# Two value units in four parts each, and an earlier split of the second half's x, in an eight-core hybrid layer

## The diff under test

Two things are changed, and the spreading of the filler with them.

First, the split of the second half's x. It goes to `hh` and `hl`, which the first half's feed-forward network has left by then, and it is spread over the units k4 to v5 on ACT (`X_HIGH`) and k5 to v6 on DVE (`X_LOW`), one slice of 128 features per unit. In the second half `xh`, `xl` and `hh`, `hl` have changed roles (`xs_hi`, `xs_lo`, `mids_hi`, `mids_lo`), and so have the addresses that the tail reuses. ACT also runs its part of stage G of chunks 0 and 4 ahead of the last SiLU of the k/v group before it.

Second, v6 and v7 are computed in four parts of six matmuls, and PE runs one part behind each of the stages tk, kk, KS, xp1 (v6) and up1, xp2, up2, xp3 (v7) of chunk 4. v5 is still whole and still ahead of stage G on PE. The convolution of v6 is made in two steps, behind up1 and xp2, that of v7 behind up3 and xp4. The other pieces are spread over the stages after these, with chunk weights of 1, 1, 1 and 0.85.

```diff
+V_PARTS = 4
+CONV_STEPS = ((0, 1, 2), (3, 4))
+X_HIGH = [("k", 4), ("k", 5)] + [("v", j) for j in range(6)]
+X_LOW = [("k", 5), ("k", 6)] + [("v", j) for j in (1, 2, 3, 4, 5, 6)]
-CHUNK_WEIGHTS = (1.15, 1, 1, 0.85)
+CHUNK_WEIGHTS = (1, 1, 1, 0.85)
-    fill.update(spread_over(mid[:-KEPT], range(NCH, 2 * NCH), LATE_ROOM, CHUNK_WEIGHTS, late_cost))
+    first = [(NCH, s) for s in STAGES[:1 + V_PARTS * (LATE - 1)]]
+    fill.update(spread_over(mid[len(first):-KEPT], range(NCH, 2 * NCH), LATE_ROOM, CHUNK_WEIGHTS, late_cost, first))
+    for place, piece in zip(first, mid):
+        fill[place] = [piece]
+        xs_hi, xs_lo, mids_hi, mids_lo = (xh, hh), (xl, hl), (hh, xh), (hl, xl)
+        XH_AT, XL_AT, HH_AT, HL_AT = HH_AT, HL_AT, XH_AT, XL_AT
...
# ACT, k/v units
-                    if p == 0 and at == ("v", HEADS - 1):
-                        act.wait_ge(acc_done, u.u + 1)
-                        for k in range(DT):
-                            act.wait_ge(x_in[1][k // (DT // 2)], 16)
-                            A(xh[:, k, :], h[:, k, :], ACT.Copy, scale=vecs[:, V_N1 + k:V_N1 + k + 1]).then_inc(nm["hi"], 1)
+                    if p == 0 and at in X_HIGH:
+                        k = X_HIGH.index(at)
+                        act.wait_ge(acc_done, ffn[0][-1].u + 1)
+                        act.wait_ge(x_in[1][k // (DT // 2)], 16)
+                        A(hh[:, k, :], h[:, k, :], ACT.Copy, scale=vecs[:, V_N1 + k:V_N1 + k + 1]).then_inc(nm["hi"], 1)
+                    if u is kv[p][-1]:
+                        stage(NCH * p, "G")
...
# DVE, k/v units
-                    if at == ("v", HEADS - 1) and p == 0:
-                        for k in range(DT):
-                            low(2, k, V_N1)
+                    if p == 0 and at in X_LOW:
+                        low(2, X_LOW.index(at), V_N1)
...
# DVE, chunks 4 to 7
                     stage(c, s)
+                    for u, n in value_steps.get((c, s), ()):
+                        conv(u, CONV_STEPS[n])
...
# PE
+            def value_part(u, s, a, z_):
...
+                if s == 0:
+                    pe.wait_ge(*lo_done(n))
+                    bank_free(u)
+                for k in range(s * DT // V_PARTS, (s + 1) * DT // V_PARTS):
+                    MM(o, hi[:, k, :], a[:, k, :], start=(k == 0), stop=False)
+                    MM(o, hi[:, k, :], z_[:, k, :], start=False, stop=False)
+                    last = MM(o, lo[:, k, :], a[:, k, :], start=False, stop=(k == DT - 1))
+                if s == V_PARTS - 1:
+                    last.then_inc(acc_done, 1)
```

More of the change, by code:

```diff
@@ L124, in bare @@
         out += [(plan.unit(kind, 0, b), None) for b in range(NB)]
-    mid += [(plan.unit("v", 1, hd, 0, [DT]), 0) for hd in range(HEADS - LATE, HEADS)]
+    for hd in range(HEADS - LATE, HEADS):
+        x = plan.unit("v", 1, hd, 0, [DT])
+        mid += [(x, j) for j in range(V_PARTS if hd > HEADS - LATE else 1)]
     bare(mid, "hT")
@@ L153, in late_cost, with spread_over @@
     return LATE_US.get(piece[0].kind, 1.72)
-def spread_over(pieces, chunks, stages, chunk_weights, cost=cost):
+def spread_over(pieces, chunks, stages, chunk_weights, cost=cost, skip=()):
     places = [(c, s) for c in chunks for s in STAGES]
     weights = [w * stages.get(s[:2], 1) for w in chunk_weights for s in STAGES]
+    weights = [0 if place in skip else w for place, w in zip(places, weights)]
     out, done, took, reached = {}, 0, 0.0, 0.0
@@ L359, in build @@
         for u, _s in mid:
-            if u.kind in ("v", "q"):
+            if u.kind in ("v", "q") and u not in conv_index:
                 conv_index[u] = len(conv_index)
@@ L505, in slot_width @@
             return u.kts[s] * (P if u.kts[s] != KPS else BLK)
+        value_steps = {}
+        for at, (u, j) in enumerate(mid[:len(first)]):
+            if j == V_PARTS - 1:
+                for n in range(len(CONV_STEPS)):
+                    value_steps.setdefault((NCH, STAGES[at + 1 + n]), []).append((u, n))
         block = ctx.enter_context(nc.Block())
@@ L763, in mid_piece @@
             def mid_piece(u, s):
+                if u.kind == "v" and u is not mid[0][0]:
+                    if s == 0:
+                        ahead(u.slots[0])
+                    return
                 if s is not None:
@@ L824, in _ @@
                 for s in STAGES:
[L825 removed]
+                    if c % NCH or s != "G":
+                        stage(c, s)
                     for u, _s in fill[c, s]:
@@ L831, in _ @@
                 for s in STAGES:
-                    stage(c, s)
+                    if c % NCH or s != "G":
+                        stage(c, s)
+                    for u, n in value_steps.get((c, s), ()):
+                        if n == len(CONV_STEPS) - 1:
+                            act.wait_ge(cv["done"], conv_index[u] + 1)
+                            A(vf[:, u.i, :], vf[:, u.i, :], ACT.Silu).then_inc(cv["silu"], 1)
                     for u, part in behind:
@@ L1021, in l2_scale @@
+                if TAPS in steps_of:
+                    STT(dst, src[:, 0:n], vecs[:, tap:tap + 1], part, mult, add).then_inc(cv["done"], 1)
             def l2_scale(batch, t):
```

66 lines of the change are left out of this document (38 added, 28 removed).

## The program it belongs to

```
h = h + 1/2 * SwiGLU_1(RMSNorm(h))
n = RMSNorm(h);  q|k|v|gates = n @ W_in
q, k, v = silu(conv4(q|k|v));  q, k = l2norm(q), l2norm(k)
per chunk:  A = strict(beta * k k^T * decay) + I
            u, w = A^-1 [v*beta | k*beta*exp(g)]
            o = (q exp(g)) S + (q k^T * decay)(u - w S);  S = S*g_last + k_dec^T (u - w S)
y_A = (rmsnorm(o) * silu(g_out)) @ W_a
y_B = (gelu(u) * (W_s LN(gelu(v)) + b)) @ W_b
h = h + (sigmoid(g_A) y_A + sigmoid(g_B) y_B) @ W_out
h = h + 1/2 * SwiGLU_2(RMSNorm(h));  out = RMSNorm(h)
```

## Where the time went without the edit

| | |
|---|---|
| median of 3 runs | 1438.87 us (1412.19, 1438.87, 1502.11) |
| the profiled execution | 1414.05 us |
| its span on the slowest core (core 7) | 1412.2 us |
| spans of the 8 cores | 1401.6 to 1412.2 us |
| PE busy | 1357.5 us, 96% of the span |
| DVE, ACT, POOL busy | 54%, 39%, 10% |

### One profiled run, no edit

The page is one execution under the profiler, slowest core; times in us unless marked ns, Lnnn a source line. Parts: engine busy times, 40 slices in busy tenths (PEclk is TensorE's granted clock), DMA queues, the critical chain, the costliest instruction groups (busy, mean ns, idle before and its releaser), DMA issues.

```text
span 1412.2 us, 25195 instructions; the slowest of 8 cores (1401.6 to 1412.2 us)
## 1 busy us (share of the span) xinstructions
PE 1357.5 (96%) x10746; PEld 1068.6 (76%) x10746; DVE 756.6 (54%) x1249; ACT 552.6 (39%) x823; POOL 139.6 (10%) x174
## 2 busy tenths in 40 slices
PE   6999999999999899999999999999978998999997
PEld 5788888888877688887888788787767665654786
DVE  4544344344668765354464435556775453423897
ACT  4422232223456642322342233345642351322785
POOL 1000000000275100000000000123311011010000
PEclk9999999999999999999999999999998999999999
DMA  5333333332433222222213222222216665447895
GB/s 169 112 104 90 102 93 102 92 99 73 140 101 100 63 76 88 78 71 80 89 62 90 76 75 68 69 84 75 89 61 190 188 192 180 137 150 251 262 338 191
DMA packets 47343, 167.74 MB, mean 119 GB/s; under 512 B 5280, under 2 KB 5424, under 8 KB 47232
## 3 DMA queue, kind: packets, MB, share of 16 engines
q1 hardware_dynamic: 45792, 161.31, 36.7%
q0 software_dynamic: 1296, 4.56, 1.0%
q10 hardware_dynamic: 144, 0.26, 0.0%
HBM read 165.58 MB, written 0.52 MB: 118 GB/s over the span
## 4 chain that ended last, share of the span: by engine, by line
PE 91%; DVE 5%; ACT 2%; issue 2%; DMA 1%; SPq 0%; DVEq 0%; ACTq 0%
PE acc L1353 21%; PE acc L1354 20%; PE acc L1355 20%; PE acc L1402 8%; PE acc L1373 2%; PE acc L1375 2%; PE acc L1374 2%; PE aux L1567 2%; PE aux L1557 1%; PE acc L1387 1%; PE aux L1609 1%; DVE w_lo L914 1%; PE aux L1450 1%; PE aux L1524 1%; PE aux L1537 1%
## 5 line engine op out<-in xcount | busy, mean ns | idle before, releaser
L620 ACT ACTIVATE w_hi<-w_raw 128x1024 fp32r<-128x1024 f32 (+1 forms) x236 | 245.1, 1041 | 566.4 <-PE acc L1355 550.1
L1353 PE MATMUL acc<-xh,w_hi 128*128 128x512 f32 (+1 forms) x960 | 386.9, 403 | 7.5 <-DVE xl L921 5.7
L1354 PE MATMUL acc<-xl,w_hi 128*128 128x512 f32 (+1 forms) x960 | 376.4, 392 | 0.0
L1355 PE MATMUL acc<-xh,w_lo 128*128 128x512 f32 (+1 forms) x960 | 376.2, 392 | 0.0
L914 DVE TENSOR_TENSOR w_lo<-w_raw,w_hi 128x1024 fp32r<-128x1024 f32 (+1 forms) x202 | 240.6, 1201 | 54.1 <-ACT w_hi L620 53.0
L1353 PEld LDWEIGHTS acc<-xh,w_hi 128*128 128x128 f32 (+1 forms) x960 | 180.9, 188 | 50.1 <-issue 8.8
L1354 PEld LDWEIGHTS acc<-xl,w_hi 128*128 128x128 f32 (+1 forms) x960 | 181.0, 188 | 39.6 <-issue 3.0
L1355 PEld LDWEIGHTS acc<-xh,w_lo 128*128 128x128 f32 (+1 forms) x960 | 180.8, 188 | 39.7
L1353 PE MATMUL acc<-hh,w_hi 128*128 128x512 f32 x352 | 139.6, 396 | 0.0
L1354 PE MATMUL acc<-hl,w_hi 128*128 128x512 f32 x352 | 137.1, 389 | 0.0
L1355 PE MATMUL acc<-hh,w_lo 128*128 128x512 f32 x352 | 137.1, 389 | 0.0
(11 more groups left out here) (287 smaller groups left out, 1587.4 us busy)
## 6 DMA issues: line engine op xcount, KB each, us to landing
w_raw<-in_w_gate SPq DMA_DIRECT2D x44, 512.0 KB, 3.5
w_raw<-in_w_up SPq DMA_DIRECT2D x44, 512.0 KB, 3.5
w_raw<-in_w_gu SPq DMA_DIRECT2D x44, 512.0 KB, 5.9
w_raw<-in_w_mix SPq DMA_DIRECT2D x40, 512.0 KB, 4.4
w_raw<-in_w_down SPq DMA_DIRECT2D x32, 512.0 KB, 3.6
w_raw<-in_w_dn SPq DMA_DIRECT2D x22, 512.0 KB, 10.1
w_raw<-in_w_k SPq DMA_DIRECT2D x16, 512.0 KB, 3.5
w_raw<-in_w_v SPq DMA_DIRECT2D x16, 512.0 KB, 3.4
```

The lines of the kernel that those rows point to most:

```text
L620: A(his[b][:, 0:w], raws[r][:, 0:w], ACT.Copy).then_inc(w_hi_done, 1)
L1353: MM(o, hi[:, k, :], a[:, k, part], start=(k == 0), stop=False)
L1354: MM(o, hi[:, k, :], z_[:, k, part], start=False, stop=False)
L1355: last = MM(o, lo[:, k, :], a[:, k, part], start=False, stop=(k == kt - 1))
```

## On the chip

The kernel now needs 0.57% less time.

| | before | changed |
|---|---|---|
| median of six runs | 1414.08 us | 1431.76 us |
| the runs that count below | 1412.19 to 1415.40 us (4) | 1403.24, 1404.80, 1405.90 us |
| ratio | | 0.9943, 95% interval 0.9926 to 0.9959 |
| the profiled execution, its span | 1414.05, 1412.2 us | 1403.24, 1401.4 us |

The change is worth 8 to 9 us, 0.6%, where 16.2 us were forecast. The kernel before took 1413.2, 1413.5 and 1412.3 us beside the three groups of experiments, and the changed kernel 1404.6 and 1405.9 us, so a difference of about 1 us tells nothing.

A forecast was written before the change was run, and what follows sets the result against it. The prediction took TensorE to bound the kernel (91% of the chain), time being won where it waits or runs slowly. 6.9 + 9.3 + 0 = 16.2 us off 1414.05 gave 1398 us; range for 8 in 10, 1388 to 1424.

The forecast's parts named there:

- likeliest case: Whole kernel: 16.2 us less, 1398 us, with its own range 1391 to 1403; chance 0.62.
- Part 1: Early x split during the k/v units: removes PE's wait and half-speed stretch, 8.4 less 1.5 us, 6.9 us won.
- the two losses: PE delayed by DVE, which POOL holds up in the x subtractions: 0.6 us at unit v2, 0.9 at stage G.
- Part 2: Value units in parts, chunk 4 from first kk matmul to x5: shorter waits and less half speed, 9.3 us won.
- sum of waits: PE's waits in chunk 4 from first kk matmul to x5: 4.9 us instead of 10.2, longest 1.9 at xp1.
- Part 3: Rest of the table, chunks 5 to 7 spread more evenly: together 0 us, bounds -2 and +2.
- z block: Chunk 6, DVE's 4.2 us of normalising z moves ahead of X and meets xp1: about 0.6 us of wait.
- Rivals 1 and 3: 1: POOL holds DVE up, 1404 us, chance 0.15; 3: DVE sets each chunk 4 stage, 1405 us, chance 0.10.
- Rival 2: Chunk 4's many short waits keep the granted clock at 0.50: slower, 1416 to 1434 us, middle 1425; chance 0.06.

The follow-up runs named there:

- hold_q: Changed kernel with the loads of q4 to q7 issued one at a time, each behind the query unit four before, not in one burst: 1401.0 us.
- hold_even: Changed kernel with q4 to q7 loads one at a time, chunks 5 to 7 filled as before, but one piece behind certain stages of chunks 5 and 6: 1398.9 us.
- burst12: Changed kernel with the eight loads of tail weights issued right behind the load of q7, no longer spread from chunk 5 on: 1399.4 us.

## Afterwards

### Why the prediction was right in class and wrong in size

- *Within 2%, and the range of 1388 to 1424:* both hold for the mean of 1404.6 us (the median of all six runs, 1431.76, lies above the range). They hold by their width: only half of the forecast gain came. The likeliest case's own range, 1391 to 1403, does not hold (1403.24 to 1405.90), and a sign that the prediction itself had named for being wrong came true: a half-speed stretch of over 4 us in chunk 4, 6.8 us behind the pause at xp4.
- *Part 1, 6.9 us:* right, the exact sum by some luck. G of chunk 4 came 6.9 us earlier. Of the two losses v2 was 0.67 us (0.6 forecast), G 0.23 (0.9), so 0.6 us went elsewhere. POOL did hold DVE: of the eight x subtractions one took 2.36 us and one 1.63, the others 0.75.

```profile
420.96 2.36 DVE L951 SCALAR_TENSOR_TENSOR hl<-h,vecs,hh 128x512 fp32r<-128x512 f32 x1 [1.95 <-ACT hh L722]
432.92 0.75 DVE L951 SCALAR_TENSOR_TENSOR hl<-h,vecs,hh 128x512 fp32r<-128x512 f32 x1
```

  That agrees with the Trainium skill, SBUF — State Buffer, Who interferes with whom; it cost no more than was allowed for.
- *Part 2, 9.3 us:* this is the step that failed, in its sum of waits: 5.4 us came (40.6 to 35.2 us in the mean of the cores). The waits for DVE were if anything set too high (xp1 1.52 for 1.9, q1 0.80 for 1.2, and none over 0.25 us at up2, xp3 and x5). What the sum left out was PE's instruction supply: 3.8 us of pauses in the mean, and the half clock that they brought (8.1 us, worth 4.0, where 0.9 was allowed). The page of before showed 2% of the chain as issue, about 28 us, and that was passed over; the table above has 6.6 us of such waits of PE before, in chunks 4 to 7. hold_q, which changes only when SP issues four loads and those behind them, brings the stretch to 31.1 us, 9.5 less than before.
- *Part 3, 0 with bounds of 2:* missed by 0.6. Chunks 5 to 7 take 173.6 us instead of 171.0. The z block costs 1.25 us, at up1 and not at xp1, where 0.6 was allowed; the rest are pauses and the half clock behind them.
- *Rivals 1 and 3* named 1404 and 1405, and the time is there, by neither mechanism: POOL did not undo part 1, and DVE's waits in chunk 4 fell from 10.8 to 3.4 us. *Rival 2* has a part in it, but short waits were not what held the clock down: with the pause gone hold_q has four to six waits of 0.2 to 1.6 us in chunk 4, no half clock on six of eight cores and 3.4 us on the other two. By the Trainium skill, TensorE: Matmul & The Clock Gate, A second HAM failure mode: psum-queue depth-cycling, such waits would cost the clock; these runs do not show it.

What stays open is where a packet waits: the runs show that it goes out as the loads issued just ahead of it land, not what makes it wait.

### What to carry to other kernels

A wait that the profile calls issue, in the middle of a group of equal instructions, is worth counting instructions for: if such waits end at the same rest by 256 and just behind an instruction packet, PE has run out of program. Fewer loads in flight when a block is due is the cure that these runs show; more large work between the groups of small matmuls makes a block last longer, but spreading it evenly gained nothing by itself (hold_even). A wait that is removed can also uncover the one that it hid, as the wait for DVE at xp4 hid the late packet of block 59. When a long filler is cut into parts to cover more stages, count the instructions per microsecond that this leaves, not only the waits that it covers. And a time that lands on a rival's number does not prove the rival: look for its wait.

### What the runs showed of the hardware that was not expected

- PE got its program in blocks of 256 instructions, one block ahead. With no load issued in the 2 us before, the next block's first instruction came 2.8 to 3.9 us after the first of the block ahead (block 66 of burst12, eight cores); with one or two loads of 512 KB issued within 0.8 us before, 5.9 to 8.7 us (block 59 of the changed kernel, eight cores).
- The pause at xp4 of chunk 4 (1.9 to 4.6 us on the eight cores) stood beside 6.8 to 10.2 us at a granted clock of 0.50, so it cost 3.4 to 5.1 us more than its length.
- A semaphore instruction that waits for nothing took PE 0.15 us (19.4 us for 128).
